# The value products of attention group B, two heads with one set of weights

### What does this kernel compute?

```python
# group A: 8 heads of 64, neighbourhood attention over a 64-wide grid (8 x 16 window) + 16 meta keys
# group B: 8 query heads on 2 key/value heads (GQA, 4 query heads each), band of +-128 keys + meta keys + sink
h = rmsnorm(x, norm1_g)
qa, ka, va, qb, kb, vb = split(h @ w_in)
qa, ka, qb, kb = (rmsnorm over each head's 64 columns)
oa = softmax(qa @ ka.T * scale + bias_a) @ va          # per head
ob = softmax([qb @ kb.T * scale + bias_b, sink])[..., :-1] @ vb   # query heads 0-3 use vb 0, 4-7 use vb 1
x = x + concat(rmsnorm(oa), rmsnorm(ob)) @ w_out
h = rmsnorm(x, norm2_g)
y = x + (silu(h @ w_gate) * (h @ w_up)) @ w_down
```

### What does the change do?

For group B, `values_of_two` takes the place of `values`: the high and low turned probabilities of two neighbouring heads lie in one tile (`pth2[i][:, e]`), and one matmul goes over the columns of both, 2 x 208 or 2 x 104. Both heads use the same value head, so the weights are the same. O of both heads lies in O_BANK side by side, 416 of its 512 columns. The products of a pair are issued where those of its second head were; the last pair's stand behind the first part of the output projection, where the last head's stood. The ring of turned probabilities of group B has two pairs (four heads) where it had three heads. `out_half` and `out_sum` are still made once for each head, at the steps that `summed_at` gives. Group A is left as it was, as is every other stage.

```diff
@@ -150,8 +150,9 @@
         xh, xl = r("xh", [P, KT, SLOTS], F32R), r("xl", [P, KT, SLOTS], F32R)
         s = Region(x_at)
         mix_rest = s("mix_rest", [P, KT - 2, NQ])
-        pth = [s(f"pth{i}", [P, B_CHUNKS, NQ], F32R) for i in range(3)]
-        ptl = [s(f"ptl{i}", [P, B_CHUNKS, NQ], F32R) for i in range(3)]
+        pth2 = [s(f"pth{i}", [P, 2, B_CHUNKS, NQ], F32R) for i in range(2)]
+        ptl2 = [s(f"ptl{i}", [P, 2, B_CHUNKS, NQ], F32R) for i in range(2)]
+        pth, ptl = ([t[:, e, :, :] for t in x for e in range(2)] for x in (pth2, ptl2))
         sel = s("sel", [PER_GROUP, 4, 2, P])
         mix_sq = s("mix_sq", [P, 4, NQ])
         assert s.offset <= r.offset
@@ -372,12 +373,32 @@
         pt_h, pt_l = (pth_a, pth), (ptl_a, ptl)
 
         def turned_p(x, n):
-            _, _, t = unit(n)
+            group, h, t = unit(n)
             c0 = first_chunk(n)
-            return x[n // PER_GROUP][n // 2 % 3][:, c0:c0 + CHUNKS, tile_cols(t)]
+            return x[group][h % (4 if group else 3)][:, c0:c0 + CHUNKS, tile_cols(t)]
+
+        def values_done(g):
+
+            return g + 1 if g < HEADS else HEADS + (g - HEADS) // 2 + 1
+
+        def out_cols(g):
+
+            at = NQ * (g % 2) if g >= HEADS else 0
+            return slice(at, at + NQ)
 
         def turned_bank(n):
             return turn_bank(n)[:, 0:CHUNKS * ROWS].rearrange("p (c q) -> p c q", q=ROWS)
+
+        def summed_at(n):
+
+            if n == UNITS + 3:
+                return 2 * HEADS - 2, 2 * HEADS - 1
+            g = (n - 5) // 2
+            if n % 2 == 1 and 0 <= g < HEADS:
+                return (g,)
+            g = n - 2 * HEADS - 7
+            i, e = divmod(n - 2 * HEADS - 7, 4)
+            return (HEADS + 2 * i + e,) if 0 <= i < HEADS // 2 - 1 and e < 2 else ()
 
         O_BANK, AUX = 7, 5
 
@@ -651,8 +672,10 @@
 
             def probs_high(n):
 
-                if n >= 6:
-                    act.wait_ge(o_done, n // 2 - 2)
+                group, h, _ = unit(n)
+                reused = n // 2 - (4 if group else 3)
+                if reused >= HEADS * group:
+                    act.wait_ge(o_done, values_done(reused))
                 if n == 2:
 
                     act.wait_ge(part_lo, NUMBER[LAST_Q] + 1)
@@ -665,12 +688,12 @@
 
             def out_half(g):
 
-                act.wait_ge(o_done, g + 1)
+                act.wait_ge(o_done, values_done(g))
                 h = g % HEADS
                 if g == 4:
 
                     act.wait_ge(w_used, len(V_PANELS) + len(PROJ))
-                act.activation(mix_of(g // 2)[own_half(h), :], one(O_BANK)[HD:P, 0:NQ], ACT.Copy).then_inc(o_half, 1)
+                act.activation(mix_of(g // 2)[own_half(h), :], one(O_BANK)[HD:P, out_cols(g)], ACT.Copy).then_inc(o_half, 1)
 
             def group_square(group, half):
                 act.wait_ge(norm_dve, 5 * group + 3 + half)
@@ -693,8 +716,8 @@
                     act.activation(mixh[:, c, :], mix_of(c), ACT.Copy).then_inc(mix_hi, 1)
 
             for n in range(UNITS + 4):
-                if n >= 5 and n % 2 == 1:
-                    out_half((n - 5) // 2)
+                for g in summed_at(n):
+                    out_half(g)
                 if n < UNITS:
                     exponent(n)
                 if n == 0:
@@ -941,7 +964,7 @@
             def out_sum(g):
                 dve.wait_ge(o_half, g + 1)
                 dst = mix_of(g // 2)[own_half(g % HEADS), :]
-                dve.tensor_tensor(dst, one(O_BANK)[0:HD, 0:NQ], dst, ALU.add).then_inc(o_out, 1)
+                dve.tensor_tensor(dst, one(O_BANK)[0:HD, out_cols(g)], dst, ALU.add).then_inc(o_out, 1)
 
             def group_inverse(group):
                 dve.wait_ge(expd, PER_GROUP * (group + 1))
@@ -982,8 +1005,8 @@
                     step_norm(LAST_Q)
                 if n == 1:
                     step_low(LAST_Q)
-                if n >= 5 and n % 2 == 1:
-                    out_sum((n - 5) // 2)
+                for g in summed_at(n):
+                    out_sum(g)
                 if n >= 2 and n - 2 < UNITS:
                     probs_low(n - 2)
                 if n == 6:
@@ -1246,8 +1269,7 @@
 
             def values(g):
 
-                group, h = divmod(g, HEADS)
-                hi, lo = pt_h[group][g % 3], pt_l[group][g % 3]
+                hi, lo = pt_h[0][g % 3], pt_l[0][g % 3]
                 pe.wait_ge(p_lo, 2 * g + 2)
                 if g:
                     pe.wait_ge(o_out, g)
@@ -1255,25 +1277,31 @@
                 if g == 0:
 
                     pe.wait_ge(mean_eps, LAST_Q + 1)
-                if g == HEADS:
+                for c in range(CHUNKS):
+                    pe.matmul(o[:, 0:NQ], va[:, c, g, :], hi[:, c, :], start=c == 0, stop=False,
+                              skip_group_check=True)
+                    op = pe.matmul(o[0:HD, 0:NQ], va[:, c, g, 0:HD], lo[:, c, :], start=False,
+                                   stop=c == CHUNKS - 1, skip_group_check=True)
+                op.then_inc(o_done, 1)
+
+            def values_of_two(g):
+
+                h = g - HEADS
+                hi, lo = pth2[h // 2 % 2], ptl2[h // 2 % 2]
+                pe.wait_ge(p_lo, 2 * g + 4)
+                pe.wait_ge(o_out, g)
+                if h == 0:
 
                     pe.wait_ge(v_lo, CHUNKS + B_CHUNKS)
-                if group == 0:
-                    for c in range(CHUNKS):
-                        pe.matmul(o[:, 0:NQ], va[:, c, h, :], hi[:, c, :], start=c == 0, stop=False,
-                                  skip_group_check=True)
-                        op = pe.matmul(o[0:HD, 0:NQ], va[:, c, h, 0:HD], lo[:, c, :], start=False,
-                                       stop=c == CHUNKS - 1, skip_group_check=True)
-                else:
-
-
-                    parts = [(1, slice(0, NQ)), (2, slice(0, NQ)), (3, slice(0, NQ)), (0, tile_cols(0)),
-                             (4, tile_cols(1))]
-                    for i, (c, q) in enumerate(parts):
-                        v = vb[:, c, h // 4, :]
-                        pe.matmul(o[:, q], v, hi[:, c, q], start=i == 0, stop=False, skip_group_check=True)
-                        op = pe.matmul(o[0:HD, q], v[:, 0:HD], lo[:, c, q], start=False, stop=True,
-                                       skip_group_check=True)
+                o = one(O_BANK)[:, 0:2 * NQ].rearrange("p (e q) -> p e q", e=2)
+
+
+                parts = [(1, slice(0, NQ)), (2, slice(0, NQ)), (3, slice(0, NQ)), (0, tile_cols(0)), (4, tile_cols(1))]
+                for i, (c, q) in enumerate(parts):
+                    v = vb[:, c, h // 4, :]
+                    pe.matmul(o[:, :, q], v, hi[:, :, c, q], start=i == 0, stop=False, skip_group_check=True)
+                    op = pe.matmul(o[0:HD, :, q], v[:, 0:HD], lo[:, :, c, q], start=False, stop=True,
+                                   skip_group_check=True)
                 op.then_inc(o_done, 1)
 
             def group_turn(group):
@@ -1359,8 +1387,10 @@
 
                 if n >= UNITS - OUT_EARLY:
                     out_group_a(n - UNITS + OUT_EARLY, FREE_CHUNKS, False)
-                if n >= 3 and n % 2 == 1:
+                if n % 2 == 1 and 3 <= n < PER_GROUP + 3:
                     values((n - 3) // 2)
+                if n >= PER_GROUP + 5 and n % 4 == 1:
+                    values_of_two((n - 5) // 2)
 
             def out_group_b(j):
                 p = INDEX["outb", j]
@@ -1376,7 +1406,7 @@
 
             out_group_a(0, SCORE_CHUNKS, True)
             group_turn(1)
-            values(2 * HEADS - 1)
+            values_of_two(2 * HEADS - 2)
             out_group_a(1, SCORE_CHUNKS, True)
             group_spread(1, 0)
             group_spread(1, 1)
```

### Where does the old version spend its time?

The page is one execution under the profiler, slowest core; times in us unless marked ns, Lnnn a source line. Parts: engine busy times, 40 slices in busy tenths (PEclk is TensorE's granted clock), DMA queues, the critical chain, the costliest instruction groups (busy, mean ns, idle before and its releaser), DMA issues.

```text
span 358.6 us, 5905 instructions; the slowest of 8 cores (355.6 to 358.6 us)
## 1 busy us (share of the span) xinstructions
PE 336.7 (94%) x2182; PEld 310.5 (87%) x2182; DVE 257.4 (72%) x476; ACT 226.7 (63%) x429; POOL 12.7 (4%) x12
## 2 busy tenths in 40 slices
PE   7799989999699966998999899999999999999995
PEld 6587778888588954877999899999999999999995
DVE  2794468977757658777487798888888888757652
ACT  3991767678568688797368776666666665545430
POOL 3000000000000202201000000000000000000000
PEclk9999999999699999899999999999999999999999
DMA  7994148444332053602746587677767777677600
GB/s 171 302 318 135 58 137 282 149 155 117 108 95 73 8 167 97 189 3 74 279 117 221 141 271 256 222 212 218 224 222 210 222 221 220 214 225 220 188 14 24
DMA packets 21260, 60.75 MB, mean 169 GB/s; under 512 B 2400, under 2 KB 4960, under 8 KB 21232
## 3 DMA queue, kind: packets, MB, share of 16 engines
q1 hardware_dynamic: 21232, 60.38, 55.0%
HBM read 59.52 MB, written 0.85 MB: 168 GB/s over the span
## 4 chain that ended last, share of the span: by engine, by line
PE 72%; DVE 11%; ACT 10%; issue 3%; DMA 2%; SPq 0%; ACTq 0%; DVEq 0%
PE bank L1392 30%; PE bank L1393 14%; PE bank L343 6%; PE bank L345 6%; PE bank L344 6%; DVE w_lo L870 4%; ACT w_hi L535 3%; PE bank L1231 3%; PE bank L1243 2%; DMA x_raw<-x_win 2%; ACT probs L603 1%; DVE ka L856 1%; PE bank L1299 1%; DVE probs L915 1%; PE bank L1274 1%
## 5 line engine op out<-in xcount | busy, mean ns | idle before, releaser
L870 DVE TENSOR_TENSOR w_lo<-w_raw,w_hi 128x1024 fp32r<-128x1024 f32 (+1 forms) x88 | 106.9, 1218 | 30.5 <-ACT w_hi L535 29.9
L535 ACT ACTIVATE w_hi<-w_raw 128x1024 fp32r<-128x1024 f32 (+1 forms) x92 | 96.1, 1047 | 22.1 <-PE bank L1393 21.0
L1392 PE MATMUL bank<-x_hl,w_hi 128*128 128x416 f32 x352 | 106.8, 369 | 1.2 <-DVE w_lo L870 1.2
L1393 PE MATMUL bank<-x_hl,w_lo 128*128 128x208 f32 x352 | 91.2, 259 | 0.0
L1392 PEld LDWEIGHTS bank<-x_hl,w_hi 128*128 128x128 f32 x352 | 66.4, 188 | 2.1 <-DVE w_lo L870 1.5
L1393 PEld LDWEIGHTS bank<-x_hl,w_lo 128*128 128x128 f32 x352 | 67.4, 191 | 0.0
L1392 PE MATMUL bank<-hidden_hl,w_hi 128*128 128x416 f32 x176 | 53.3, 368 | 0.0
L1393 PE MATMUL bank<-hidden_hl,w_lo 128*128 128x208 f32 x176 | 45.6, 259 | 0.0
L343 PE MATMUL bank<-xh,w_hi 128*128 128x208 f32 (+3 forms) x128 | 43.4, 339 | 1.5 <-DVE w_lo L870 1.2
L345 PE MATMUL bank<-xh,w_lo 128*128 128x208 f32 (+3 forms) x128 | 40.6, 318 | 0.0
L344 PE MATMUL bank<-xl,w_hi 128*128 128x208 f32 (+3 forms) x128 | 40.6, 317 | 0.0
(11 more groups left out here) (137 smaller groups left out, 537.6 us busy)
## 6 DMA issues: line engine op xcount, KB each, us to landing
w_raw<-panels SPq DMA_DIRECT2D x91, 512.0 KB, 4.7
bias<-table_a SPq DMA_DIRECT2D x16, 208.0 KB
bias<-table_b SPq DMA_DIRECT2D x16, 208.0 KB
x_raw<-x_win SPq DMA_DIRECT2D x7, 408.0 KB, 10.2
x_res<-x_win SPq DMA_DIRECT2D x1, 832.0 KB, 7.9
y_out<-y_sb SPq DMA_DIRECT2D x8, 104.0 KB, 3.6
w_raw<-panels SPq DMA_DIRECT2D x2, 256.0 KB, 5.1
x_raw<-x_win SPq DMA_DIRECT2D x1, 256.0 KB, 5.3
```

Source lines behind the costliest of these rows:

```text
L535: act.activation(hi_lo(p)[0][:, cols], raw(p)[:, cols], ACT.Copy).then_inc(w_hi_done, 1)
L870: dve.tensor_tensor(lo[:, cols], raw(p)[:, cols], f32(hi[:, cols]), ALU.subtract).then_inc(w_lo_dve, 1)
L1392: pe.matmul(out, w[0], hl.rearrange("p a q -> p (a q)"), start=start, stop=False, skip_group_check=True)
L1393: return pe.matmul(out[:, 0:NQ], w[1], hl[:, 0, :], start=False, stop=stop, skip_group_check=True)
```

### How fast was the old version?

| what | value |
|---|---|
| time, median of 2 runs | 360.48 us (360.42 to 360.55) |
| the profiled execution's own time | 360.36 us |
| its span on the slowest core (core 2) | 358.6 us |
| spans of the 8 cores | 355.6 to 358.6 us |
| mean granted TensorE clock of the cores | 0.980 to 0.995 of full speed |
| TensorE busy | 336.7 us, 94% |
| VectorE busy | 257.4 us, 72% |
| ScalarE busy | 226.7 us, 63% |
| group B's value matmuls | 80 (40 on high parts, 40 on low parts), first at 142.5 us, last near 171.6 us |

### What did the forecast say?

Three engines were taken to limit group B's attention, about 30 us, in turns. Savings of three times 0.4 us, 1.2 at most, less something for bursts and the last two heads, left about 0.8: 359.7 us, range 358.9 to 360.6.

### Faster or slower?

Slower: a run takes 1.6% more time than it did.

The changed kernel took 366.0 us (median of 11 runs), the kernel before 360.8 us in the same comparison. The ratio is 1.0157, with a 95% interval of 1.0137 to 1.0177: about 5.7 us slower.

A forecast was written before the change was run, and what follows sets the result against it.

The forecast's parts named there:

- the work removed: Group B's value matmuls on TensorE: a pair of heads costs 1.56 us instead of 1.96, 1.6 us for four pairs.
- The 1.2 us that was given to them: Group B's attention: of four pairs' savings, three times 0.4 us lie where TensorE limits, 1.2 us at most.
- The last pair: Output projection: both heads must be added up before the matmuls at 173.14; their consecutive sums use up the slack there.
- what lies on the path: Group B's attention: TensorE limits at pairs one, two and four, VectorE and ScalarE at the third; 1.2 us at most.
- the bursts and the last two heads' sums: Deductions in group B: 1.56 us bursts may briefly starve ScalarE, last sums use up slack; about 0.8 us gain is left.
- The rival named: Group B: bursts delay scores by 0.58 us, last sums hold TensorE 0.4; three delays against 1.2 give 361.4; no separate chance.

### Why was the prediction wrong?

The prediction was 359.7 us, with a range of 358.9 to 360.6; the kernel took 366.0, against 360.8 before. The direction was wrong as well as the size. In this part a turn is the four transposes of one unit's probabilities, and the mean core is the mean span of all listed cores with a granted clock above 0.96.

**The main cause.** The value products of two heads form one burst of 1.6 us at full clock, and both heads' results are only to be read at its end. ScalarE and VectorE work in order, and their copies and sums of those results stood ahead of work whose inputs were ready: the next exponential and the low part of the turned probabilities. On core 1 ScalarE waited 2.17 us where it had waited 1.13, and VectorE 3.06 us where it had waited 1.79. In the next sum VectorE waited 1.03 us, about as long as before (1.09), but now with the low part behind it that TensorE needed next. So the turns of units 24 and 28 waited 1.41 and 1.19 us where they had not waited. Keeping the burst and the wide matmuls, but putting the two heads' sums into one step, behind the exponential and the low part, brought the mean core from 361.5 to 357.4 us, with 357.0 before the change. So 4.0 of 4.5 us are the order on ScalarE and VectorE, and what it brings with it. The exponential's place alone is the largest single part that was seen: with the same edit but the exponential left behind the copies, the mean core took 359.2 us, 1.8 more, and the units 21 to 25 took 8.2 us at the full clock instead of 7.4. The time of the slowest core with the order mended was not measured in a comparable execution.

**Its multiplier.** Part of this reached the time through the clock. Low-clock time behind 130 us rose from 3.4 us on every core to a mean of 11.5. With 27 useless matmuls put into TensorE's waits, and the order of the other engines left alone, it fell to 6.8 and the ratio from 1.0157 to 1.0101, which is 2.0 us (0.8 us for the mean core). As the slowest of eight cores sets the time, it also matters that the cores spread more: the standard deviation of a core's span over the listed runs was 1.1 us before and 1.6 after.

**What held: the work removed.** A pair was to cost 1.56 us instead of 1.96, and took 1.61. With the products narrow, in the same pairs and at the same place, the kernel took 368.2 us (ratio 1.0209, 1.0164 to 1.0253), so the wide matmuls do save time: 1.9 us by the ratios, whose intervals overlap, and 0.9 us by the mean core. The 1.2 us that was given to them lies between. The last pair, whose sums come one behind the other and were feared to hold TensorE up, did no harm: on a core without a late stretch of low clock (core 1) the time from the last unit's turn to the end went from 192.1 to 191.6 us.

**The step that failed: what lies on the path.** It was said that ScalarE's and VectorE's work stays as it is, that TensorE sets the pace for the first two pairs, and that the bursts and the last two heads' sums cost about 0.4 us in all. The amount of work did stay; its place in two in-order queues against the burst did not. A TensorE without idle time from 150 to 158 us was read as the limit, but the other two were busy for 6.1 and 7.2 us of 8 there: a ring of three engines, each a wait away from the others. At the full clock, the four units from 21 to 25 went from 7.14 to 8.42 us and the next four from 6.39 to 7.96: a loss of 2.85 us over the first two pairs, where a gain of 0.8 less a small cost was forecast.

**The rival named had a wrong mechanism.** It said that the burst holds back the next scores by 0.58 us. On core 1 the scores that the other engines needed next had been made ahead of the burst, and VectorE was done with them at 147.3 us; the scores behind the burst (from 149.8) were taken at 151.2 without a wait. What was held back stood behind the copies and sums. The rival also had no term for the clock, and ended at 361.4 us.

**A constraint behind the burst.** The two heads share a bank, and ScalarE waits for a signal that comes after the last product of both. The Trainium skill's page "PSUM — Partial Sum Buffer" (section on bank collisions) says that two engines may not access the same bank and quadrant at the same time, even at other columns; no run here shows such a collision, nor was it tried to read the first head sooner.

**What stays open.** Mended order leaves the mean core 0.5 us above the kernel before (357.4 against 356.9 on its chip), although the wide matmuls should put it below. The two loops account for as much: 7.4 us against 7.1 from unit 21 to 25, and 6.7 against 6.4 from 25 to 29. The 4.0 us were not split cleanly into waits and clock: the useless matmuls took away only part of the added low-clock time, as 6.8 us a core remained.

### What carries over to other kernels?

When two results are merged into one burst, look at what stands behind the reads of that burst in each in-order engine, and move everything that is already ready ahead of them; a saving on the busiest engine is worth nothing if the others stop for its whole length. Where three engines wait for one another and each is busy for over 75%, no engine's busy row tells the path: go by which wait ends last, step by step. And where TensorE's waits get longer, look at the granted clock for a second bill: here low-clock time rose from 3.4 to 11.5 us a core.

### What did the runs show of the hardware that was not expected?

- Useless work made the kernel faster: 27 matmuls over 256 columns in TensorE's waits took the ratio from 1.0157 to 1.0101. The granted clock of core 7 from 166 to 174 us was 0.79 in the changed kernel and 1.00 with them.
- Low stretches came in lengths of about 3.4 us or twice that (once three times, with narrow products in pairs), and one of them came late: five cores of the changed kernel had it at 178 or 179 us. On core 7 TensorE shows 8.00 us busy of 8 from 166 to 174 and 10.00 of 10 from 174 to 184, so no wait stood in the 13 us before it. What did stand there, at 177.2 us, were the sixteen matmuls of group B's normalisation (L1327), which use 16 partitions of 128. The kernel before has the same sixteen at 173 us and no low stretch behind them; with the useless matmuls in place six of eight cores had one at 175 to 177 us. Why is open, and no run was made for it.
- At the full clock six matmuls over 416 columns took 1.21 us (156.61 to 157.82) where twelve over 208 take 12 x 0.117 = 1.40, and four over 208 took 0.40 where eight over 104 take 8 x 0.07 = 0.56. Half the number of matmuls thus saves only 18% of a pair's 1.96 us (1.61 instead).
